# An encoder step on eight cores: layer 0's first weights go through 16-bit DRAM copies, and the reloads of x and the first rows' steps move

## The diff under test

Three DRAM tensors are added. When GpSimd reaches the first steps of heads 3, 4 and 5 it issues a cast of w_a_o, of w_ff1's first quarter and of w_ff2's first quarter of layer 0 from float32 into them; the later loads of these weights read the 16-bit copies, each after its cast has landed. SyncE reloads tile 16 and tile 13 of x at the step after head 7's cache steps, behind the waits that stood after item 135, and tiles 14 and 15 after the last step. One output buffer (ON) moves out of tile 13's place, and a scratch tile (TMJ) becomes bf16. At the start, ScalarE copies a turned row tile out of PSUM before it squares the tile three further on, and the small steps for lambda and for the bias table move by one to four items.

```diff
--- before.py
+++ after.py
@@ -314,6 +314,9 @@
 
     wo16_d = nc.dram_tensor("wo16_scr", [128, 8, D], BF16).ap()
     w1a16_d = nc.dram_tensor("w1a16_scr", [128, 8, D], BF16).ap()
+    wo16a_d = nc.dram_tensor("wo16a_scr", [128, 8, D], BF16).ap()
+    w1a16a_d = nc.dram_tensor("w1a16a_scr", [128, 8, D], BF16).ap()
+    w2a16a_d = nc.dram_tensor("w2a16a_scr", [128, 8, D], BF16).ap()
     w2a16_d = nc.dram_tensor("w2a16_scr", [128, 8, D], BF16).ap()
     e8_d = nc.dram_tensor("e8_scr", [16, 384], F32).ap()
 
@@ -354,8 +357,8 @@
         QK16 = [at("qk16_%d" % i, 54272 + 512 * i if i < 5 else B_AT + 26368 + 1536 * (i - 5), [128, 2, 128], BF16) for i in range(11)]
         OC = at("oc", 57344, [128, 2, 258], F32)
         OF = [at("of%d" % i, 57344 + 2112 + 1056 * i, [128, 2, 129], F32) for i in range(2)]
-        TMJ = at("tmj", 57344 + 4224, [128, 2, 129], F32)
-        ON = [at("on%d" % i, (62624, 63136, 63648, 56832, 64768)[i], [128, 2, 128], BF16) for i in range(5)]
+        TMJ = at("tmj", 57344 + 4224, [128, 2, 129], BF16)
+        ON = [at("on%d" % i, (62624, 63136, 63648, 62112, 64768)[i], [128, 2, 128], BF16) for i in range(5)]
         gsubr = at("gsubr", 57344 + 6816, [128, 128], F32)
         S8 = [at("s8_%d" % i, 57344 + 7328 + 32 * i, [128, 8], F32) for i in range(3)]
 
@@ -435,6 +438,7 @@
         oadd_done = [sig("oadd_done%d" % i) for i in range(2)]
 
         w16_out = [dsig("w16_out%d" % i) for i in range(3)]
+        w16a_out = [dsig("w16a_out%d" % i) for i in range(3)]
         w1_in = [dsig("w1_in%d" % i) for i in range(2)]
         w2_in = [dsig("w2_in%d" % i) for i in range(2)]
         up_done, relu_done, h1_done, down_done, hadd_done = (
@@ -528,25 +532,25 @@
                     if q < 136:
                         turn_queries_keys(q)
                         store_keys_values(q)
-                    if q == 14:
+                    if q == 16:
                         e.wait_ge(ext_done.sem, ext_done.at(2))
                         e.dma_start(out=e8_d, in_=e8[:]).then_inc(*e8_out.up())
-                    if q == 135:
-
-                        for i in range(11):
-                            e.wait_ge(kv_out[i].sem, kv_out[i].at(ALL_USES[i]))
-                            e.wait_ge(qk_in[i].sem, qk_in[i].at(ALL_USES[i]))
-                        e.wait_ge(v_done.sem, v_done.at(136))
-                        e.dma_start(out=h[:, 16, :], in_=x_d[SEQ:NTOK, :]).then_inc(*x_in[16].up())
                 for n in L0["done"][g - 2]:
                     turn_block(n)
                 if g == L0["cache_done"][7] + 1:
                     e.wait_ge(pv_done.sem, pv_done.at(L0["cache_done"][7] + 1))
                     e.dma_start(out=grow[:], in_=g_mlp_d[0].partition_broadcast(128)).then_inc(*grow_in.up())
+
+                    for i in range(11):
+                        e.wait_ge(kv_out[i].sem, kv_out[i].at(ALL_USES[i]))
+                        e.wait_ge(qk_in[i].sem, qk_in[i].at(ALL_USES[i]))
+                    e.wait_ge(v_done.sem, v_done.at(136))
+                    for t in (16, 13):
+                        e.dma_start(out=h[:, t, :], in_=x_d[t * 128:(t + 1) * 128, :]).then_inc(*x_in[t].up())
                 if g == L0["count"] + 2:
                     for i in range(5):
                         e.wait_ge(o_in[i].sem, o_in[i].at((71 - i) // 5 + 1))
-                    for t in (13, 14, 15):
+                    for t in (14, 15):
                         e.dma_start(out=h[:, t, :], in_=x_d[t * 128:(t + 1) * 128, :]).then_inc(*x_in[t].up())
                 for k in L0["norms"][g - 2]:
                     turn_rows(k)
@@ -697,23 +701,30 @@
                     if q == 119:
 
                         e.wait_ge(item_done.sem, item_done.at(119))
-                        e.dma_start(out=Wo[0][:, 0:3, :], in_=wao_d[:, 0:3, :]).then_inc(*wo_in[0].up())
+                        e.wait_ge(w16a_out[0].sem, w16a_out[0].at(1))
+                        e.dma_start(out=Wo[0][:, 0:3, :], in_=wo16a_d[:, 0:3, :]).then_inc(*wo_in[0].up())
                     if q == 135:
 
                         e.wait_ge(rot_done.sem, rot_done.at(136))
                         e.wait_ge(item_done.sem, item_done.at(136))
-                        e.dma_start(out=Wo[0][:, 3:8, :], in_=wao_d[:, 3:8, :]).then_inc(*wo_in[0].up())
+                        e.dma_start(out=Wo[0][:, 3:8, :], in_=wo16a_d[:, 3:8, :]).then_inc(*wo_in[0].up())
 
                         e.wait_ge(pv_done.sem, pv_done.at(L0["head_at"][7]))
                         e.wait_ge(prod_done.sem, prod_done.at(136))
-                        e.dma_start(out=W1[0][0][:], in_=wff1_d[0, 0]).then_inc(*w1_in[0].up())
+                        e.wait_ge(w16a_out[1].sem, w16a_out[1].at(1))
+                        e.dma_start(out=W1[0][0][:], in_=w1a16a_d).then_inc(*w1_in[0].up())
                 for u in range(7):
                     if g == L0["cache_done"][u] + 1:
                         load_cache(u + 1)
+                if g in (L0["head_at"][3], L0["head_at"][4], L0["head_at"][5]):
+                    i = L0["head_at"].index(g) - 3
+                    dst, src = ((wo16a_d, wao_d), (w1a16a_d, wff1_d[0, 0]), (w2a16a_d, wff2_d[0, 0]))[i]
+                    e.dma_start(out=dst, in_=src).then_inc(*w16a_out[i].up())
                 if g == L0["count"]:
 
                     e.wait_ge(pv_done.sem, pv_done.at(L0["count"]))
-                    e.dma_start(out=W2[0][0][:], in_=wff2_d[0, 0]).then_inc(*w2_in[0].up())
+                    e.wait_ge(w16a_out[2].sem, w16a_out[2].at(1))
+                    e.dma_start(out=W2[0][0][:], in_=w2a16a_d).then_inc(*w2_in[0].up())
 
             def load_w1(l, fg):
                 if fg == 1:
@@ -976,9 +987,9 @@
                         products(q)
                     else:
                         add_rows(0, q, q - 136)
-                    if q == 12:
+                    if q == 14:
                         lambda_sums()
-                    if q == 15:
+                    if q == 16:
                         lambda_value()
                 for n in L0["done"][g - 1]:
                     block_squares(n)
@@ -1122,10 +1133,10 @@
                     load_x(9 + 2 * t)
                 if 10 + 2 * t < NT:
                     load_x(10 + 2 * t)
+                first_rows_out(t)
                 if t + 3 < NT:
                     first_squares(t + 3)
-                first_rows_out(t)
-                if t == 13:
+                if t == NT - 1:
                     e.wait_ge(lam_step.sem, lam_step.at(2))
                     e.activation(out=lams[:, 2:4], in_=lams[:, 0:2], func=AF.Exp).then_inc(*lam_exp.up())
 
```

## The computation

```python
hn = rmsnorm(h, g_attn[0])                       # 2176 rows x 1024 on each core
q, k, v = jnp.split(hn @ w_a_qkv[0], 3, axis=-1) # 8 heads of 2 x 64 (q, k) and 128 (v)
q, k = rope(q, pos), rope(k, pos)                # k and v are also outputs ("akv")
p = softmax(q1 @ k1 / 8) - lam * softmax(q2 @ k2 / 8)   # block-causal; samples also read a cache of 1024 rows
o = rmsnorm(p @ v, a_subln[0]) * (1 - lam0)
h = h + o @ w_a_o[0]
h = h + square(relu(rmsnorm(h, g_mlp[0]) @ w_ff1[0])) @ w_ff2[0]   # 1024 -> 4096 -> 1024
# layer 1: shared keys and values, band attention with a learned bias, the same kind of MLP; a final rmsnorm
```

## The kernel as it stood

| what | us |
|---|---|
| median of 3 runs (2029.3 to 2036.95) | 2034.87 |
| the profiled execution, and its span | 2033.53, 2031.0 |
| TensorE busy | 1860.4 (92% of the span) |
| VectorE, ScalarE, GpSimd busy | 828.6, 774.5, 678.2 |
| TensorE busy in 330 to 340 us, clock | 3.26 of 10, 0.88 |
| TensorE busy in 400 to 410 us, clock | 5.88 of 10, 1.00 |
| TensorE busy in 535 to 550 us, clock | 0.00 of 15, 0.89 to 0.50 |
| TensorE busy in 656 to 1128 us (layer 0's MLP and what follows) | 470.29 of 472 |

### Its profile

One profiled execution on the slowest core, in us unless ns is written; L12 is line 12 of the kernel. 1 busy time (PEld: TensorE's weight loads), 2 busy tenths in 40 slices (PEclk: granted clock), 3 DMA queues, 4 the chain that ended last, 5 costly groups with the idle time before them and its releaser, 6 DMA issues.

```text
span 2031.0 us, 43134 instructions; the slowest of 8 cores (2012.3 to 2031.0 us)
## 1 busy us (share of the span) xinstructions
PE 1860.4 (92%) x14888; PEld 953.0 (47%) x14888; DVE 828.6 (41%) x1912; ACT 774.5 (38%) x1085; POOL 678.2 (33%) x1257
## 2 busy tenths in 40 slices
PE   4799998998597999999999998989789999999997
PEld 2455554555353444444444455445334444444443
DVE  4666775667365121111114435555464111211134
ACT  5456654565353211111133325666543111111232
POOL 5645554454122423332253011011024223233332
PEclk9899999999798999999999999999799999999999
DMA  9756665665726224315055464454543402122012
GB/s 235 131 95 115 117 112 113 120 114 91 147 48 126 59 42 67 58 21 104 1 90 83 83 113 78 78 101 88 146 97 64 83 1 52 32 42 42 1 73 104
DMA packets 215154, 171.00 MB, mean 84 GB/s; under 512 B 155584, under 2 KB 197728, under 8 KB 210272
## 3 DMA queue, kind: packets, MB, share of 16 engines
q0 software_dynamic: 12192, 82.19, 22.4%
q1 hardware_dynamic: 200304, 77.15, 18.4%
q10 hardware_dynamic: 2448, 8.91, 1.4%
HBM read 176.42 MB, written 38.30 MB: 106 GB/s over the span
## 4 chain that ended last, share of the span: by engine, by line
PE 73%; DMA 8%; issue 5%; SPq 5%; DVE 4%; POOL 3%; ACT 1%; DVEq 0%; ACTq 0%; POOLq 0%
PE ps L1398 23%; PE pf L1380 12%; PE po L1380 11%; DMA akv<-kv 4%; PE po L1314 4%; PE pf L1240 4%; PE pf L1447 3%; PE pf L1454 2%; PE pf L1443 2%; SPq L505 2%; PE ps L1277 2%; PE pf L1248 2%; PE ps L1491 2%; PE po L1525 2%; PE pf L1422 1%
## 5 line engine op out<-in xcount | busy, mean ns | idle before, releaser
L995 DVE TENSOR_TENSOR h<-ps,h 128x1024 f32<-128x1024 f32 x136 | 166.6, 1225 | 731.0 <-PE ps L1398 731.0
L1143 ACT ACTIVATE pt<-ps 128x1024 bf16<-128x1024 f32 (+2 forms) x312 | 299.6, 964 | 229.8 <-PE ps L1277 169.3
L1162 ACT ACTIVATE rl<-po 128x512 f32<-128x512 f32 (+1 forms) x160 | 84.8, 532 | 490.4 <-PE po L1380 484.3
L1240 PE MATMUL pf<-wqkv,A 128*128 128x384 bf16 x1088 | 231.9, 333 | 11.7 <-DVE kv L893 7.2
L744 POOL TENSOR_TENSOR h1a<-rl 128x512 bf16<-128x512 f32 (+1 forms) x160 | 147.8, 926 | 255.0 <-ACT rl L1162 253.3
L744 POOL TENSOR_TENSOR h1b<-rl 128x512 bf16<-128x512 f32 (+1 forms) x160 | 145.1, 911 | 254.8 <-ACT rl L1162 254.0
L1314 PE MATMUL po<-vx,pt 128*128 128x129 bf16 x2176 | 178.1, 225 | 34.3 <-DVE oc L903 33.7
L1209 ACT ACTIVATE pt<-ps 128x768 bf16<-128x768 f32 (+2 forms) x184 | 154.1, 866 | 99.1 <-DVE ps L1028 51.1
L1314 PEld LDWEIGHTS po<-vx,pt 128*128 128x128 bf16 x2176 | 128.4, 99 | 87.3 <-issue 82.2
L1162 ACT ACTIVATE rl<-pf 128x512 f32<-128x512 f32 (+1 forms) x160 | 85.3, 533 | 153.5 <-PE pf L1380 140.1
L1099 ACT ACTIVATE jk<-h 128x1024 bf16<-128x1024 f32 x68 | 71.8, 1056 | 159.5 <-DVE h L995 92.9
(11 more groups left out here) (141 smaller groups left out, 2516.6 us busy)
## 6 DMA issues: line engine op xcount, KB each, us to landing
akv<-kv SPq DMA_DIRECT2D x136, 128.0 KB, 3.2
y<-ys SPq DMA_DIRECT2D x17, 512.0 KB, 2.6
cv<-cavx POOLq DMA_DIRECT2D x8, 1040.0 KB, 16.2
ck<-cakt POOLq DMA_DIRECT2D x8, 1024.0 KB, 10.9
w1b<-w_ff POOLq DMA_DIRECT2D x4, 2048.0 KB, 13.4
w2b<-w_ff POOLq DMA_DIRECT2D x4, 2048.0 KB, 14.2
h<-x ACTq DMA_DIRECT2D x13, 512.0 KB, 15.0
wqkv<-w_a_qkv POOLq DMA_DIRECT2D x16, 384.0 KB, 8.0
```

The costliest lines, as they stand in the source:

```text
L995: e.tensor_tensor(h[:, t, :], PS[k % 2][:].rearrange("p a n -> p (a n)"), h[:, t, :], ALU.add).then_inc(*hadd_done[l].up())
L1143: e.activation(out=PT[g % 3][:, :, 0:n], in_=PS[g % 2][:, :, 0:n], func=AF.Exp, scale=0.125).then_inc(*exp_done.up())
L1162: e.activation(out=RL[fc % 2][:, 0:n], in_=ring4(k)[:, 0:n], func=AF.Relu).then_inc(*relu_done[l].up())
L1240: ins = e.matmul(PF[:, q % 2, 0:384], A[:, kc, t * 128:(t + 1) * 128], W[u % 2][:, kc, :], start=(kc == 0), stop=(kc == 7))
```

## On the chip

The edit cost 1.7% of the run time.

The changed kernel takes 2069.73 us (2067.58 to 2070.87), the kernel before, beside it, 2035.91 us. The ratio is 1.0167 (95% interval 1.0137 to 1.0198), so it is slower by about 34 us, above the forecast range.

The account below looks back on a forecast made before the run. Layer 0's attention was taken as bound by TensorE, waiting where SyncE's stores and transposes meet weight or cache load bursts on the DMA engines. 2034.9 - 22 (gains) + 30 (three casts) = 2043 us, range 2018 to 2062.

Parts of the forecast that it names:

- the gains: Layer 0's attention: TensorE's two waits shrink, 13 us plus 3 for the clock and 6 at the end, together 22 us.
- The cost of a cast: Heads 3 to 5 of layer 0's attention: 10 us for each cast, of at most 18.7, 30 us in all.
- The clock: After TensorE's 17.2 us wait for a transposed block: clock at half speed, 3 us counted as gain.
- two bursts in a row: Casts right behind cache loads: a second burst finds the slack of five buffers, some 10 us, used up; 10 us each.
- The strongest way to the other side: Casts' packets alternate with stores', 2 us each, gains whole: 2019 us; chance of faster by over 0.5% was 0.27.
- The gain of the moved reload of tile 16: TensorE's 17.2 us wait for a transposed output block: 13 us saved, plus 3 us for the clock.
- The gain at the end of attention: TensorE's 10.0 us wait for VectorE's add: 6 us saved by early row tile 13 and w2's 16-bit quarter.
- The 16-bit loads: End of attention: w2's quarter loads in 9.7 instead of 14.7 us, part of the 6 us gain there.

## Afterwards

### Why the prediction was wrong

The forecast was 2043 us, slower, within 2018 to 2062; it came out at 2069.7 us. The direction and its reason held: the casts hold up key/value stores and cost more than the rest of the change gains. As means over the eight cores, the cost of the casts was set too small by 22 us and the gains too small by 5; and the casts drew the cores apart, so that the slowest one lost 12 us more than the mean.

**Main cause.** Three weight casts from DRAM to DRAM, issued whole while attention stores and transposes on the same 16 DMA engines, hold those up. With them alone added to the old kernel it took 2114.7 us instead of 2035.9; with the whole change but them it took 2021.5 us. Two key/value stores issued around casts landed 42 and 45 us later, against at most 21.9 before on the slowest core, GpSimd's waits for such stores rose from 16.8 to 88.0 us, and TensorE's wait for the buffer of a finished projection, which VectorE had not yet copied out, from 6.3 to 54.5 us.

**The cost of a cast: the step that failed.** The prediction put 10 us on each, 30 in all, and took the 18.7 us in which a cast landed in the MLP for the most that one could cost. Measured from cache load to cache load, each cost 16.3, 18.4 and 17.7 us as the mean of the cores, 52.4 in all, and a single core of the changed kernel lost up to 31 us to one (84.6 us between two cache loads against 53.7). The landing of a cast where nothing else is stored is no bound: among stores and transposes the second and third took 42.8 and 38.6 us on the slowest core, and for parts of that time the engines moved 55 to 77 GB/s. The clock came on top, and was in the gains of the sum but not in its losses: from 250 to 525 us it stood at 0.50 for 59 us as the mean of the cores, against 21 before. How many of the 52 us are its share, no run separates.

**That it is two bursts in a row.** The prediction took the cost of a cast from its place behind a cache load. This was only a part. Moving the whole casts at least ten steps from any cache load brought 2043.9 us, and a cast with no other load within nine steps still cost 10.4 us in its stage. Cutting the casts into 2048-byte packets in place brought 2038.0; both edits together brought 2050.5, so these are not two shares that add up. The same small slices, one of 256 KB every four steps, took 2012.4 us. So with small packets the loss needs the burst. With the same spread and packets of 16384 bytes it was 2048.4 us, so packets eight times as large cost 36 us with no burst at all. The Trainium skill's page "DMA: Bandwidth & Descriptors", section "Queues, rings and completion order", says that each DMA engine takes turns between its queues packet by packet, and finishes one before it switches. The traces agree in part: with large packets the casts' pieces landed in 4.6 us instead of 6.1 to 8.1, and GpSimd's waits for stores doubled on the slowest core, from 26.6 to 54.5 us, but the average store landed no later (5.6 us against 6.2), only a few of them far later. That rule alone does not explain why one packet of 32768 bytes took up to 27.7 us among stores and transposes, and 3.4 us on average in the MLP on the slowest core.

**The strongest way to the other side**, casts that alternate with the stores and cost 2 us each, 2019 us in all, was not this kernel. It is the one with small slices spread over the steps: its casts cost 2.1, 0 and 2.4 us by stage, and it took 2012.4 us.

**The gain of the moved reload of tile 16.** The prediction put most of TensorE's 17.2 us wait for a transposed block on SyncE's own wait ahead of that reload, 16 us with the clock. Without the casts and the 16-bit loads, the moved reloads gained 4.7 us in that stage, and TensorE still waited 13.5 us for such a block, because its transpose landed 19.95 us after its issue, beside float32 weight loads. The wait had two causes that ended at about the same time, and the moved reload took away only the first. The 16-bit loads took away the second: with both, the wait was 2.3 us and the stage 14.9 us shorter. So the 16 us came out nearly right, by a change that the prediction had not counted there.

**The gain at the end of attention.** The prediction counted 6 us of the 10.0 us wait for VectorE's add. From the first load of w2 to the next the kernel gained 10.5 us, 5.2 of them without casts and 16-bit loads, where that wait is 1.0 us in all, and 5.3 with the 16-bit loads.

**The 16-bit loads.** The prediction gave them a part of 6 us. In these two stages they are worth 10.2 + 5.3 = 15.5 us, and 14.5 in a second pair of kernels that differs in these loads alone. In that pair w1's quarter lands in 12 to 17 us on the eight cores instead of 20 to 24, and TensorE waits 1.2 to 6.2 us in all for transposed blocks instead of 12.2 to 17.7: the burst beside those blocks got shorter. The gains come to 1.7 at the start, 14.9 and 10.5 us, 27.1 in all, where the prediction counted 22. Which of the small moves at the start brings the 1.7 us was not tried.

**What stays open.** Why the DMA engines nearly stop in some casts and not in others, at the same step on different cores (21.2 to 42.8 us for the second), no run isolates. Whether it takes a DRAM destination was not tried.

### What to carry to other kernels

Price a background copy by what it does to the transfers that share its engines, and not by its own landing in a quiet stage: here 18.7 us there became up to 42.8 us, and 52 us of lost time for three, more on the slowest core, which sets the time. Cut such a copy into small packets and also spread it over many steps; here small packets in bursts took 2038.0 us and large ones spread out 2048.4, no faster than the 2033 to 2036 us of the kernel before, and small packets spread out took 2012.4 against 2033.5 beside it, of which some 14 us are gains that the change has without any cast. Where two things hold up one wait, take both away before you count it as a gain.

### What the runs showed of the hardware

- A whole [128, 8, 1024] cast (float32 to bf16) from DRAM to DRAM ran as 64 packets of 32768 bytes, the same cast into SBUF as 128 of 16384, and a column slice of it as packets of 2048.
- With whole casts in attention, between 58 and 139 packets of each core took over 4 us from 250 to 560 us, on the slowest core also 512-byte packets of SyncE's queue, up to 13.1 us; before, no packet took more than 3.1 us.
- From 340 to 360 us the DMA share read 1.98 and 1.71 at 77 and 75 GB/s, and from 430 to 440 us 1.93 at 175. A high share is no sign of bytes moved.
- TensorE's granted clock stood at 0.50 from 450 to 470 us, after it had worked 1.01 of 10 us before that, and was at 1.00 again from 480 us, after ten microseconds with 6.96 us of work.
